# Keys join the decays as logarithms, the attention's sum of squares stands at the front of the next step, and the output product takes even head rows first

### What is the reference?

```python
z = rms_norm(x, norm_mix) @ w_in        # 2048 x 7168
q_a, k_a, v_a, q_r, f_r, i_r, g_r = split(z)
o_att = attend(q_a, k_a, v_a, lam)      # per head: QK norm, rotary, two softmaxes
o_att = rms_norm(o_att, att_gain) * (1.0 - lam_init)
log_f = log(lbf + (1.0 - lbf) * sigmoid(zf))
k_r = (1.0 - lbf) * sigmoid(-zf)
# recurrence, chunk by chunk
b = cumsum(log_f)
o = causal((q * exp(b)) @ (k * exp(-b)).T) @ v + (q * exp(b)) @ S
S = exp(b_last) * S + (k * exp(b_last - b)).T @ v
o_rnn = rms_norm(o, rnn_gain) * silu(g_r)
x = x + concat([o_att, o_rnn]) @ w_out
x = x + conv_ffn(rms_norm(x))           # 2048 -> 5632 -> 2048
x = x + sigmoid(rms_norm(x) @ w_pg) * (p @ w_pp)
```

### What does the change do?

Three things change.

- The recurrence's key factor: GpSimd multiplied the exponentials by the key `r_k`. Now ScalarE takes the logarithm of the key (with a bias of 1e-37), VectorE subtracts it from the running sum of decays once, and the exponentials of those differences hold the key. The two products with the query `z_r` move from GpSimd to VectorE, and GpSimd has no work in the head steps.
- The attention's sum of squares: its task belongs to the step after. ScalarE takes its logarithm beside the other logarithms, its exponential beside the other exponentials, and VectorE scales the attention output (`mix_a`) at the end of half chunk 2, where it was in half chunk 0.
- The output product: its rows are taken in the order 0, 2, 4, ... 14, 1, 3, ... 15. The operand's first tiles are built while the last input chunk runs, six of them on VectorE before the last gate block is evacuated.

```diff
-    21: ["score3"], 22: ["w2"], 24: ["w3", "s_out"], 25: ["s_turn", "att_out"], 27: ["ssq_a"],
+    21: ["score3"], 22: ["w2"], 24: ["w3", "s_out"], 25: ["s_turn", "att_out"],
 RECURRENCE = {
-    3: ["i_nat"], 7: ["kh_nat"], ...
+    0: ["ssq_a"], 3: ["i_nat"], 7: ["kh_nat"], ...
+MIX_ORDER = list(range(0, KT, 2)) + list(range(1, KT, 2))
+MIX_DIRECT = (MIX_ORDER.index(HEADS - 1), MIX_ORDER.index(KT - 1))
+EARLY_MIXED = 6
...
-        w_out = a["w_out"][0].rearrange("(k p) m -> p k m", p=P)
+        w_out = a["w_out"][0].rearrange("(k two p) m -> two p k m", two=2, p=P)
...
-            sp.dma_start(xT[:, k, :], mix_d[k]).then_inc(flag(f"mix_in{k}"), 16)
+            sp.dma_start(xT[:, k, :], mix_d[MIX_ORDER[k]]).then_inc(flag(f"mix_in{k}"), 16)
...
-                    for k in range(HEADS - 1):
+                    for k in range(HEADS // 2):
                         mix_back(k)
                     b, v = scratch.task("att_out", HEADS - 2)
                     sp.wait_ge(full[b], v)
...
 # TensorE
         def step(plan, it, h, r):
+            if r is not None:
+                small("ssq_a", it, r, None)
             for s in range(HALVES):
...
 # ScalarE
-                    act.wait_ge(w_used, C_OUT)
-                    for k in range(4):
+                    act.wait_ge(w_used, C_OUT - 1)
+                    for k in range(HEADS):
                         mixed_back(k)
...
-                if r is not None and s == 0:
-                    small("ssq_a", it, r, None)
...
                     func(r_kh[:, :], z_f[:, 0:SEQ], ACT.Ln).then_inc(flag("log_f"), 1)
+                    act.wait_ge(flag("r_k_done"), r + 1)
+                    func(r_e[:, :], r_k[:, 0:SEQ], ACT.Ln, bias=K("tiny")).then_inc(flag("log_k"), 1)
+                    b = take("ssq_a", it)
+                    func(two(rr[:, :]), m_wide(b), ACT.Ln, scale=1.0 / P, bias=K("eps")).then_inc(free[b], 1)
                 if r is not None and s == 2:
+                    act.wait_ge(*read("ssq_a", it))
+                    func(rr[:, :], rr[:, :], ACT.Exp, scale=-0.5).then_inc(flag("rr_a"), 1)
...
 # VectorE
+                if h is None and s == 0:
+                    for k in range(EARLY_MIXED):
+                        mixed(k, xT[:, k, :])
                 if r is not None and s == 0:
                     evacuate("g", r, z_g)
...
-                if r is not None and s == 0:
-                    small("ssq_a", it, r, None)
...
-                    dve.tensor_tensor(r_kh[:, :].rearrange("p (c t) -> p c t", t=P),
-                                      rb[:, :, P - 1:P].broadcast_to([P, BLOCKS_T, P]), rb, ALU.subtract).then_inc(flag("b_left"), 1)
+                    dve.wait_ge(flag("log_k"), r + 1)
+                    dve.tensor_tensor(r_e[:, :], r_b[:, :], r_e[:, :], ALU.subtract).then_inc(flag("b_less_k"), 1)
+                    dve.wait_ge(flag("b_less_k"), r + 1)
+                    dve.tensor_tensor(r_kh[:, :].rearrange("p (c t) -> p c t", t=P), rb[:, :, P - 1:P].broadcast_to([P, BLOCKS_T, P]),
+                                      r_e[:, :].rearrange("p (c t) -> p c t", t=P), ALU.subtract).then_inc(flag("b_left"), 1)
...
+                    rk = r_e[:, :].rearrange("p (c t) -> p c t", t=P)
                     for i in range(SUBS):
                         w, mid = (i + 1) * SUB, i * SUB + MID
-                        dve.tensor_tensor(r_km(i), rb[:, :, mid:mid + 1].broadcast_to([P, BLOCKS_T, w]), rb[:, :, 0:w],
+                        dve.tensor_tensor(r_km(i), rb[:, :, mid:mid + 1].broadcast_to([P, BLOCKS_T, w]), rk[:, :, 0:w],
                                           ALU.subtract).then_inc(flag("mid_b"), 1)
+                    small("ssq_a", it, r, None)
+                if r is not None and s == 4:
+                    dve.wait_ge(flag("exp_mid"), r + 1)
+                    dve.tensor_tensor(r_qm[:, :], z_r[:, 0:SEQ], r_qm[:, :], ALU.mult).then_inc(flag("r_qm_done"), 1)
+                if r is not None and s == 6:
+                    dve.wait_ge(flag("exp_b"), r + 1)
+                    dve.wait_ge(flag("r_qm_done"), r + 1)
+                    dve.tensor_tensor(r_qd, z_r[:, 0:SEQ], r_e[:, :], ALU.mult).then_inc(flag("r_qd_done"), 1)
...
 # GpSimd
-        def step(plan, it, h, r):
-            if r is None:
-                return
-            pool.wait_ge(flag("exp_left"), r + 1)
-            pool.wait_ge(flag("r_k_done"), r + 1)
-            nc.gpsimd.tensor_tensor(r_kh[:, :], r_k[:, 0:SEQ], r_kh[:, :], ALU.mult).then_inc(flag("r_kh_done"), 1)
...
```

More of the change, by code:

```diff
@@ L99 @@
     16: ["s_score"], 17: ["score1"], 18: ["w0"], 19: ["s_prob", "score2", "w1"],
-    21: ["score3"], 22: ["w2"], 24: ["w3", "s_out"], 25: ["s_turn", "att_out"], 27: ["ssq_a"],
[1 row of a table added]
 }
 RECURRENCE = {
-    3: ["i_nat"], 7: ["kh_nat"], 9: ["upd"], 11: ["intra"], 14: ["rnn"], 16: ["s_upd"], 18: ["s_rnn"], 20: ["ssq_r"],
+    0: ["ssq_a"], 3: ["i_nat"], 7: ["kh_nat"], 9: ["upd"], 11: ["intra"], 14: ["rnn"], 16: ["s_upd"], 18: ["s_rnn"], 20: ["ssq_r"],
 }
@@ L142, in close @@
         self.base = [b + times * self.per for b in self.start]
-    def last(self, it):
-        return 1, it * self.per + self.start[1]
     def place_ffn(self):
@@ L180 @@
 _n = 0
-for _name, _w in (("ident", P), ("ones", P), ("eps", 1),
+for _name, _w in (("ident", P), ("ones", P), ("eps", 1), ("tiny", 1),
                   ("swap", P), ("ones64", P), ("cos", T), ("sin", T),
@@ L228, in constants @@
     put("coef", np.stack([p % 2 == 0, -(p % 2.0)], 1).astype(np.float32))
+    put("tiny", np.full((P, 1), 1e-37, np.float32))
     put("eps", np.full((P, 1), EPS, np.float32))
@@ L536, in x_back @@
         def x_back(k):
-            if k % HEADS < HEADS - 1:
+            if k not in MIX_DIRECT:
                 sp.wait_ge(flag("act_lo_ready"), KT + k + 1)
@@ L554, in step @@
                     if j >= 2:
-                        load(C_OUT + j, j % 2, w_out, 0, KC, j * P)
+                        load(C_OUT + j, j % 2, w_out[0], 0, KC, j * P)
                     if j == 2:
-                        for k in range(HEADS - 1):
+                        for k in range(HEADS):
                             x_back(k)
-                    if 4 <= j < 4 + HEADS - 1:
+                    if 4 <= j < 4 + HEADS - 1 and HEADS + j - 4 not in MIX_DIRECT:
                         x_back(HEADS + j - 4)
@@ L600, in visit @@
                         step(plan, h - 1, h, h - 1, pages)
-                    load(C_OUT, 0, w_out, 0, KC, 0)
-                    load(C_OUT + 1, 1, w_out, 0, KC, P)
+                    load(C_OUT, 0, w_out[0], 0, KC, 0)
+                    load(C_OUT + 1, 1, w_out[0], 0, KC, P)
                     b, v = scratch.task("w3", HEADS - 2)
@@ L614, in visit @@
                     sp.wait_ge(flag("v_nat_out"), HEADS * 32)
[L615 to L618, removed]
+                    for k in range(HEADS // 2, KT):
+                        if k not in MIX_DIRECT:
+                            mix_back(k)
+                    for k in MIX_DIRECT:
+                        x_back(k)
                 else:
@@ L622, in visit @@
                 for n in range(HALVES // 2, KT):
-                    load(C_OUT + n, n % 2, w_out, 0, KC, n * P)
+                    load(C_OUT + n, n % 2, w_out[0], 0, KC, n * P)
                 for n in range(2):
-                    load(C_RNN + n, n, w_out, KC, KC, n * P)
+                    load(C_RNN + n, n, w_out[1], 0, KC, n * P)
                 sp.wait_ge(flag("act_lo_ready"), 2 * KT)
@@ L636, in visit @@
                     for n in range(2):
-                        load(it * 2 + (C_RNN + n), n, w_out, KC, KC, it * (2 * P) + n * P)
+                        load(it * 2 + (C_RNN + n), n, w_out[1], 0, KC, it * (2 * P) + n * P)
             elif what == "ffn":
@@ L806, in small @@
             elif name == "kh_nat":
-                b = task(name, it, [("r_kh_done", m)])
+                b = task(name, it, [("exp_left", m)])
                 for j in range(4):
@@ L811, in small @@
             elif name == "intra":
-                b = task(name, it, [("r_km_done", m), ("r_qm_done", m)])
+                b = task(name, it, [("exp_km", r * SUBS + SUBS), ("r_qm_done", m)])
                 for j in range(BLOCKS_T):
@@ L878, in step @@
                 for name in plan[s]:
-                    small(name, it, h, r)
+                    if name != "ssq_a":
+                        small(name, it, h, r)
             pad(it)
@@ L1088, in small @@
             m = None if r is None else r + 1
[L1089 to L1095, removed]
+            if name in ("ssq_q", "ssq_k", "ssq_r"):
+                b, v = take(name, it), scratch.task(name, it)[1]
                 count = DK if name in ("ssq_q", "ssq_k") else P
@@ L1102, in small @@
                         act.wait_ge(flag("zn_done"), h * 2 + 2)
-                elif name == "ssq_a":
-                    act.wait_ge(*evacuated("r", h))
                 elif name == "ssq_q":
@@ L1111, in small @@
```

(21 more changed lines are left out.)

### Where does the old version spend its time?

The page is one execution under the profiler, slowest core; times in us unless marked ns, Lnnn a source line. Parts: engine busy times, 40 slices in busy tenths (PEclk is TensorE's granted clock), DMA queues, the critical chain, the costliest instruction groups (busy, mean ns, idle before and its releaser), DMA issues.

```text
span 2914.1 us, 53469 instructions
## 1 busy us (share of the span) xinstructions
PE 2854.0 (98%) x20027; PEld 2628.8 (90%) x20027; DVE 1496.9 (51%) x2459; ACT 1058.3 (36%) x1465; POOL 97.9 (3%) x75
## 2 busy tenths in 40 slices
PE   6999999999999999999999999999999999999998
PEld 5888888888888898999999999999999999998998
DVE  5455555454554645445554445545455444555454
ACT  4455455455464434222332222332223322234322
POOL 2011010010110100000000000000000000000000
PEclk8999999999999999999999999999999999999999
DMA  5333334333434432333233332333323333232332
GB/s 195 95 112 112 92 93 119 100 101 99 115 102 147 143 97 81 88 92 91 83 93 95 93 91 84 93 94 93 94 79 94 99 90 94 85 90 86 105 105 86
DMA packets 547898, 291.46 MB, mean 100 GB/s; under 512 B 15848, under 2 KB 538914, under 8 KB 547786
## 3 DMA queue, kind: packets, MB, share of 16 engines
q1 hardware_dynamic: 516762, 268.55, 31.6%
q10 hardware_dynamic: 31040, 21.46, 2.3%
HBM read 268.50 MB, written 21.63 MB: 100 GB/s over the span
## 4 chain that ended last, share of the span: by engine, by line
PE 92%; DVE 4%; ACT 2%; issue 2%; SPq 0%; DMA 0%; DVEq 0%; ACTq 0%
PE product L908 27%; PE product L912 14%; PE product L910 14%; PE product L909 14%; PE product L911 13%; PE scratch L709 2%; PE scratch L717 2%; DVE w_lo L1451 1%; PE scratch L816 1%; ACT L1084 1%; PE scratch L763 1%; DVE r_km L1665 1%; DVE act L1689 1%; PE scratch L802 1%; PE scratch L840 0%
## 5 line engine op out<-in xcount | busy, mean ns | idle before, releaser
L908 PE MATMUL product<-act,w_hi 128*128 128x512 f32 x2816 | 1150.0, 408 | 34.0 <-DVE act L1689 14.7
L1451 DVE TENSOR_TENSOR w_lo<-w_raw,w_hi 128x1024 fp32r<-128x1024 f32 (+1 forms) x496 | 606.5, 1223 | 556.3 <-ACT w_hi L1073 556.2
L1073 ACT ACTIVATE w_hi<-w_raw 128x1024 fp32r<-128x1024 f32 (+1 forms) x496 | 514.4, 1037 | 965.4 <-PE product L912 943.4
L912 PE MATMUL product<-act,w_lo 128*128 128x264 f32 x2816 | 808.7, 287 | 0.0
L910 PE MATMUL product<-act,w_hi 128*128 128x264 f32 x2816 | 804.8, 286 | 0.0
L909 PE MATMUL product<-act,w_hi 128*128 128x264 f32 x2816 | 802.8, 285 | 0.0
L911 PE MATMUL product<-act,w_lo 128*128 128x256 f32 x2816 | 795.5, 282 | 0.0
L910 PEld LDWEIGHTS product<-act,w_hi 128*128 128x128 f32 x2816 | 533.5, 189 | 129.0
L908 PEld LDWEIGHTS product<-act,w_hi 128*128 128x128 f32 x2816 | 536.5, 191 | 61.6 <-issue 32.6
L909 PEld LDWEIGHTS product<-act,w_hi 128*128 128x128 f32 x2816 | 536.2, 190 | 1.3
L912 PEld LDWEIGHTS product<-act,w_lo 128*128 128x128 f32 x2816 | 535.9, 190 | 0.0
(11 more groups left out here) (250 smaller groups left out, 2407.3 us busy)
## 6 DMA issues: line engine op xcount, KB each, us to landing
w_raw<-in_w_in SPq DMA_DIRECT2D x112, 512.0 KB, 3.8
w_raw<-in_w_gate SPq DMA_DIRECT2D x88, 512.0 KB, 3.8
w_raw<-in_w_up SPq DMA_DIRECT2D x88, 512.0 KB, 3.8
w_raw<-in_w_down SPq DMA_DIRECT2D x64, 384.0 KB, 3.4
w_raw<-in_w_down SPq DMA_DIRECT2D x64, 320.0 KB, 3.2
w_raw<-in_w_out SPq DMA_DIRECT2D x32, 512.0 KB, 3.9
w_raw<-in_w_ple_gate SPq DMA_DIRECT2D x32, 384.0 KB, 3.4
k_pages<-in_cache_k SPq DMA_DIRECT2D x128, 64.0 KB, 2.8
```

Of the source, the lines that this page charges most:

```text
L908: pe.matmul(both, hi, x[:, k, :, 0:TA], start=begin, stop=False)
L912: mm = pe.matmul(far, lo, x[:, k, 1, TA:T], start=False, stop=end)
L1073: act.activation(w_hi[:, slot, 0:n, :], w_raw[:, slot, 0:n, :], ACT.Copy).then_inc(w_hi_ready, 1)
L1451: dve.tensor_tensor(flat(w_lo[:, slot, 0:n, :]), flat(w_raw[:, slot, 0:n, :]), flat(w_hi[:, slot, 0:n, :]).bitcast(F32), ALU.subtract).the ...
```

### What were the times without the change?

| | before |
|---|---|
| time, median of 3 runs | 2913.36 us (2911.27 to 2917.11) |
| the profiled execution: its own time, its span | 2916.26 us, 2914.1 us |
| TensorE matmul (PE), busy | 2854.0 us, 98% |
| TensorE weight load (PEld), busy | 2628.8 us, 90% |
| VectorE (DVE), busy | 1496.9 us, 51% |
| ScalarE (ACT), busy | 1058.3 us, 36% |
| GpSimd (POOL), busy | 97.9 us, 3% |
| chain that ended last, by engine | PE 92%, DVE 4%, ACT 2%, issue 2% |
| mean granted TensorE clock | 0.989 of full speed |

### Faster or slower?

New time over old: 0.9953, so close to no change.

| | before | after |
|---|---|---|
| median of 5 runs each | 2914.0 us (2911.27 to 2917.11) | 2900.93 us (2900.3 to 2902.14) |
| ratio after to before | | 0.9953, 95% interval 0.994 to 0.9966 |
| traced run: span | 2914.1 us | 2898.7 us |
| its mean granted clock of TensorE | 0.9888 | 0.9904 |
| GpSimd busy | 97.9 us | 20.1 us |

What follows compares the result with a forecast made beforehand. TensorE, busy for 98% of the span, was taken to set the end. About 7 us from low-half waits and 3.8 us at the output product, about 11 us, took 2913.4 to 2902 us, range 2896 to 2909.

Steps and rivals of the forecast that it cites:

- both terms of the forecast: About 7 us from waits for low halves in the head steps and 3.8 us at the output product, about 11 us.
- The wait for low halves returns: Head steps, fourth weight chunk: VectorE 3 to 4 us ahead, so about 7 of TensorE's 7.7 us of waits return.
- Two causes: VectorE late at the fourth chunk: operations long while GpSimd multiplied by the keys, and the scaling behind ScalarE's two table loads.
- The wait for the gate block stays: Head steps: six waits for the gate block's evacuation, 4.9 us, stay, as the sum of squares keeps its place.
- the stop of 3.16 us: Output product: TensorE's stop on the last head goes, as that head now belongs to the second half.
- the other: Output product: TensorE's other stop, 1.4 us, becomes an ordinary wait for the gate block of about 0.8 us.
- TensorE's own work stays the same: Whole kernel: the change leaves TensorE's own work as it was.
- The way to slower: Scaling holds ScalarE's queue at the attention output's store; weight splits 2 to 3 us late: about 2922 us, slower chance 0.06.

### Why was the prediction right, and where a step of it was not?

The kernel went from 2914.0 to 2900.93 us (ratio 0.9953, interval 0.994 to 0.9966); 2902 was forecast. **The main cause is that TensorE no longer waits for the low half of the fourth weight chunk at the start of each head step.** VectorE made that half too late. The stretch that holds it fell from 14.90 to 13.52 us a step, 9.7 us over seven steps, and the wait for low halves there from 7.7 us to none. In the traces another 4.8 us lie at the start of the output product in the last step, but the time does not show them: with the logarithms of the keys alone, which leave that place as it was, the kernel took 2900.97 us, as little as with all three changes. Only the span times the mean granted clock, an estimate of the span at full clock, tells the two apart, as a mean over all runs of each: 2881.8 us before, 2873.9 with the logarithms alone, 2869.6 for the new kernel. So both terms of the forecast are there at full clock, and that the time itself came within 2 us of their sum is in part luck, since the granted clock, of which the forecast said nothing, moved as well.

- *The wait for low halves returns, about 7 us, since VectorE comes 3 to 4 us sooner.* Right in kind and undersized: 9.7 us. The term was read from the list of waits, which gives a stop 1.1 us on average, where the stretch around it gained 1.38 us: the list counts from the last matmul's shown end, 0.16 us after the next one would have started, and leaves out 0.10 us behind the stop. VectorE came about 4 us sooner, 16.7 us behind the sum of squares instead of 21.7, with about 1 us of that from the sum's own shift. Two causes had been given, VectorE held beside GpSimd and the scaling with its table loads in the way, as if both were needed. With the logarithms of the keys alone, which take GpSimd's products away, the kernel took 2900.97 us; with the scaling moved, the new output order and GpSimd's products left in, it took 2901.11 us, and the waits for low halves were gone in both but for one of 0.3 us. Either cure is enough.
- *The wait for the gate block stays at 4.9 us, since the sum of squares keeps its place on TensorE.* This step failed. The sum kept its place among the products, but moved across the jump of TensorE's loop (seven of the nine head steps are one loop). The wait for the gate block fell to 0.3 us, and 7.5 us of gaps behind the jump, ahead of the sum, took its place. The forecast of no gain came true all the same, but not for its reason: the stretch with the gate block grew by 0.3 us in all. And the gap did not prove a loss to be had back: with the sum put back in front of the jump the kernel took 2903.02 us, no less than the new one.
- *The output product gains 3.8 us: the stop of 3.16 us goes, and the other shrinks from 1.4 to 0.8 us.* The first stop went; the second did not shrink, which is the step that failed here: it measured 1.48 us before and 1.61 us after. In the new kernel VectorE makes six operand tiles before the last gate block and starts the evacuation 1.5 us after the sum of squares began, where it was 0.2 us before (934.46 against 932.94 now, 942.35 against 942.15 then). Still the stretch fell from 19.00 to 14.19 us, 4.8 us: 3.0 us of idle time, somewhat less than forecast, and 1.8 us of busy time that nobody had reckoned with, as the granted clock rose from 0.91 to 1.00 there. The term also depends on the others. With the new output order alone the kernel did not get faster (ratio 1.0, 0.999 to 1.0009): 2.6 us of waits for low halves followed where there had been 0.4. With the logarithms and the output order together it took 2902.27 us, against 2900.97 with the logarithms alone: behind the 4.6 us gained stood 1.7 us of such a wait and a stretch 3.0 us longer at a lower granted clock (0.97 against 0.99).
- *TensorE's own work stays the same.* The matmuls did. Its granted clock did not: 0.9888 before and 0.9904 after in the traced runs. The span times the clock moved by 10.5 us in these two runs (12.2 us in the means), close to the 11 us of the forecast, so about 5 us of the 15.4 us between the two spans go with the clock. Whether the change earns the better clock is open. The runs of one kernel differ as much: with the logarithms alone one run was granted 0.989 and took 2905.88 us, three were granted 0.992 and took 2897.58 to 2902.55 us.
- *The way to slower: ScalarE's queue held at the store of the attention output, late splits, late tiles.* It did not come about. The high half of the fourth chunk did hold VectorE, for 1.32 us in the step looked at, but ScalarE had itself been idle for 2.66 us until TensorE had turned the input block, VectorE was ahead by then, and no wait of TensorE for low halves or tiles is left in this part.

The whole sum of the two traces: 9.7 us in the stretches with the fourth chunk, 4.8 us and 0.7 us in the last step, 0.7 us in the long rest of the steps and 0.7 us behind the last step, less 0.3 us in the steps and 0.9 us before them, make 15.4 us.

### What carries over to other kernels?

Where one engine sets the time and waits briefly for another, ask how large each delay ahead of that wait is, against the wait itself. Here two delays, VectorE's operations stretched beside GpSimd and the scaling with its table loads, were each larger (2.7 and some 3.5 us) than the wait of 1.1 us a step, so either cure brought nearly everything, and the times show nothing more for the second. And a stop taken away pays only if what follows is ready sooner too: the new output order alone removed 4.8 us in one place and the kernel stayed where it was. Where changes are this small, compare the span times the granted clock too, over several runs.

### What did the runs show of the hardware?

- GpSimd's elementwise products lengthened VectorE's operations with two SBUF inputs, from 0.68 to 1.76 us and from 0.76 to 1.77 us, and left one that reads PSUM and SBUF at 0.68 us.
- Behind each of the six jumps back of TensorE's loop over the head steps stands a gap of 1.04 to 1.45 us in the new kernel, with no engine named that it waits for.
- In a list of waits a stop of TensorE looked shorter than it was: 1.1 us a step by the list, 1.38 us gained when it went.
- In the stretch with the stop of 3.16 us the granted clock was 0.91, in both kernels that keep the stop (the one before and the one with the logarithms alone), and 1.00 in all five without it. In the stretch of some 195 us behind, up to the ConvFFN's first gate block, it was 0.97 to 0.99 in all seven kernels: 0.97 and 0.99 in the two with the stop, 0.97 or 0.98 in the five without. What decides where TensorE drops to its lower level these runs do not show.
- A switch between logarithm and sigmoid or exponential cost ScalarE its table load of 1283 ns and next to nothing more. In the new kernel:

```profile
711.64 0.62 ACT L1090 ACTIVATE r_o<-z_g 128x520 f32<-128x520 f32 x1
712.28 1.28 ACT L1090 ACT_TABLE_LOAD   x1
713.57 0.63 ACT L1090 ACTIVATE r_kh<-z_f 128x512 f32<-128x512 f32 x1
```

From the end of one function (712.26) to the start of the next it is 1.31 us. The Trainium skill, "ScalarE: Activation LUTs", section "What ACT_TABLE_LOAD costs", gives 1283 ns for the load, which agrees, and about 2.66 us for a whole switch with a drain, which these rows do not show; the measurement decides.
